# One merged closing norm, reordered by the transposes, and products made while the roots are taken

## What was changed

`after_experts` now serves both layers: in the second it stores the residual, takes the RMS factor, and its transposes write their columns in the plain order of rows; `norm_to_hT` is gone, and `project` reloads the residual. The modulation sums (`tail.add_up`) stand behind the last mix, and the transposes go in another order. In `Handover`, `gated` and `scaled` multiply by the gate and scale rows in instructions of their own, and `residual` and `modulate` are one instruction each. The gate sums (`gate_after`) stand between the transposes of tiles 1 and 2 in `by_tile`; in `window_projection` they stay between those of tiles 2 and 3. The small tables of `attention` move into the memory of a row. Cut to its core:

```diff
+        if i > NT and self.out is not None:
+            act.wait_ge(self.x_sq, t)
...
     def square_x(self, act, t):
         act.wait_ge(self.x_added, t + 1)
-        if t >= 2:
-            act.wait_ge(self.turned, t - 1)
-        self.k.nc.scalar.activation(self.xn[:, t % 2, :], self.k.x[:, t, :], ACT.Square, accum_out=self.sx[:, t:t + 1]).then_inc(self.x_sq, 1)
+        act.wait_ge(self.half_sq, (t if self.whole else NT + t) + 1)
+        self.k.nc.scalar.activation(self.junk[:].rearrange("p a n -> p (a n)"), self.k.x[:, t, :], ACT.Square,
+                                    accum_out=self.sx[:, t:t + 1]).then_inc(self.x_sq, 1)
         act.wait_ge(self.x_sq, t + 1)
         self.k.nc.scalar.activation(self.rx[:, t:t + 1], self.sx[:, t:t + 1], ACT.Sqrt, scale=1.0 / D, bias=self.eps[:]).then_inc(self.x_root, 1)
...
+    def gated(self, dve, t, link, a, b):
+        dve.wait_ge(self.y_out, (t if self.whole else NT + t) + 1)
+        if t >= 2 and self.out is not None:
+            dve.wait_ge(self.turned, t - 1)
+        link(self.k.nc.vector.tensor_tensor(self.xn[:, t % 2, a:b], self.y[:, t, a:b], self.gate[:, a:b], ALU.mult))
+
     def residual(self, dve, t, link):
-        V, y, x = self.k.nc.vector, self.y[:, t, :], self.k.x[:, t, :]
+        V, gated, x = self.k.nc.vector, self.xn[:, t % 2, :], self.k.x[:, t, :]
         dve.wait_ge(self.y_root, t + 1)
         link(V.reciprocal(self.ry[:, t:t + 1], self.ry[:, t:t + 1]))
-        link(V.scalar_tensor_tensor(y, y, self.ry[:, t:t + 1], self.gate, ALU.mult, ALU.mult))
-        V.tensor_tensor(x, x, y, ALU.add).then_inc(self.x_added, 1)
+        V.scalar_tensor_tensor(x, gated, self.ry[:, t:t + 1], x, ALU.mult, ALU.add).then_inc(self.x_added, 1)
+
+    def scaled(self, dve, t, link):
+        dve.wait_ge(self.x_added, t + 1)
+        if t == 0:
+            dve.wait_ge(self.row_out, 2)
+        link(self.k.nc.vector.tensor_tensor(self.xn[:, t % 2, :], self.k.x[:, t, :], self.scale[:], ALU.mult))
 
     def modulate(self, dve, t, link):
         V, xn = self.k.nc.vector, self.xn[:, t % 2, :]
         dve.wait_ge(self.x_root, t + 1)
-        if t == 0:
-            dve.wait_ge(self.row_out, 2)
         link(V.reciprocal(self.rx[:, t:t + 1], self.rx[:, t:t + 1]))
-        link(V.scalar_tensor_tensor(xn, self.k.x[:, t, :], self.rx[:, t:t + 1], self.scale[:], ALU.mult, ALU.mult))
-        V.tensor_tensor(xn, xn, self.shift[:], ALU.add).then_inc(self.in_made, 1)
+        V.scalar_tensor_tensor(xn, xn, self.rx[:, t:t + 1], self.shift[:], ALU.mult, ALU.add).then_inc(self.in_made, 1)
...
         hand.turn(pe, 1)
+        hand.gate_after(pe)
         hand.turn(pe, 2)
-        hand.gate_after(pe)
         hand.turn(pe, 3)
...
             k.nc.vector.tensor_tensor(yv, yv, hand.pair(t), ALU.add).then_inc(hand.y_out, 1)
         else:
             k.nc.vector.tensor_tensor(y[:, 512:D], y[:, 512:D], k.ps[:, 4 + t, :], ALU.add).then_inc(hand.y_out, 1)
+            hand.gated(dve, t, link, 512, D)
             hand.add_halves(dve, t)
+            hand.gated(dve, t, link, 0, 512)
+            return
+        hand.gated(dve, t, link, 0, D)
 
     if hand.out is None:
         for t in range(NT):
...
     sum_of(1)
     if hand.late_rows is not None:
         hand.scale_out(dve, hand.late_rows)
+    hand.scaled(dve, 0, link)
     hand.modulate(dve, 0, link)
     hand.residual(dve, 1, link)
+    hand.scaled(dve, 1, link)
     sum_of(2)
     hand.modulate(dve, 1, link)
     hand.low(dve, 0)
     hand.residual(dve, 2, link)
+    hand.scaled(dve, 2, link)
     sum_of(3)
     hand.modulate(dve, 2, link)
     hand.low(dve, 1)
     hand.residual(dve, 3, link)
+    hand.scaled(dve, 3, link)
...
-def norm_to_hT(k, out, rms, eps, scale, shift, affine=None, store=None, src=None, mod=None, router=None, ahead=None, reload=None):
...
-    turned = out is not None
+    last = store is not None
...
-            if turned:
-                tail.load(sp)
-                sp.wait_ge(mixed, NT)
-                k.load_ahead(sp, ahead)
-            sp.wait_ge(gb_landed, 32)
-            if store is not None:
-                for t in range(NT):
+            tail.load(sp)
+            if last:
+                for t in range(NT - 1):
                     sp.wait_ge(x_done, t + 1)
                     sp.dma_start(store[t], k.x[:, t, :]).then_inc(k.x_moved, 16)
+            sp.wait_ge(mixed, NT)
+            k.load_ahead(sp, ahead)
+            sp.wait_ge(gb_landed, 32)
+            if last:
+                sp.wait_ge(x_done, NT)
+                sp.dma_start(store[NT - 1], k.x[:, NT - 1, :]).then_inc(k.x_moved, 16)
...
-                if turned and t == 1:
-                    tail.add_up(pe)
-            if turned:
-                pe.wait_ge(var_y, NT)
-                pe.wait_ge(normed_y, NT)
-                pe.wait_ge(tail.mod_done, 1)
-                for t in range(NT):
-                    pe.wait_ge(normed_x, t + 1)
-                    for q in range(KD):
-                        mm = pe.transpose(k.ps[:, q, t * P:(t + 1) * P], xn(t)[:, q * P:(q + 1) * P], k.ident[:])
-                        if t == NT - 1:
-                            mm.then_inc(t_done, 1)
+            tail.add_up(pe)
+
+            def columns(q, t):
+                return k.ps[:, q, :].rearrange("p (i r) -> p i r", r=CLS)[:, :, t] if last else k.ps[:, q, t * P:(t + 1) * P]
+
+            def transposes(t, qs):
+                for q in qs:
+                    mm = pe.transpose(columns(q, t), xn(t)[:, q * P:(q + 1) * P], k.ident[:])
+                    if t == NT - 1:
+                        mm.then_inc(t_done, 1)
+
+            pe.wait_ge(var_y, NT - 1)
+            pe.wait_ge(normed_y, NT - 1)
+            for t in range(2):
+                pe.wait_ge(normed_x, t + 1)
+                transposes(t, (0, 1, 4, 5))
+            pe.wait_ge(var_y, NT)
+            pe.wait_ge(normed_y, NT)
+            for t in range(2):
+                transposes(t, (2, 3))
+            pe.wait_ge(normed_x, 3)
+            transposes(2, range(6))
+            pe.wait_ge(tail.mod_done, 1)
+            for t in range(3):
+                transposes(t, (6, 7))
+            pe.wait_ge(normed_x, NT)
+            transposes(NT - 1, range(KD))
+            if last:
+                pe.wait_ge(low_dve, 2)
+                for j in range(KD):
+                    mm = pe.matmul(k.ps[:, j // 4, (j % 4) * P:(j % 4 + 1) * P], k.mod[:, 16 + j:17 + j].to_broadcast([P, P]), k.ident[:],
+                                   start=True, stop=True)
+                mm.then_inc(gate_made, 1)
...
+                elif last:
+                    nc.scalar.activation(xn(t), k.x[:, t, :], ACT.Copy, scale=f).then_inc(normed_x, 1)
...
+                if r == 1 and last:
+                    v = var[:, 1, t:t + 1]
+                    link(V.scalar_tensor_tensor(v, mv[:, 1, t, 0:1], mv[:, 1, t, 0:1], mv[:, 1, t, 1:2], ALU.mult, ALU.add))
+                    V.tensor_scalar(v, v, RMS_EPS, None, ALU.add).then_inc(var_x, 1)
+                    return
...
-                if turned and t == NT - 1:
-                    tail.finish(dve, link)
-            if not turned:
-                return
+            tail.finish(dve, link)
...
-            after_experts(k, l, rows, wts, early, affine, store=last_store)
+            mod_b = A["mod_b_2"][0, 0]
+            after_experts(k, l, rows, wts, early, affine, (k.sums_2[0], mod_b, 24, k.mod, (8,), A["norm_gains_2"][0, 0:2]), hT,
+                          k.first_halves(A["e_w_in_2"][0].rearrange("(k p) n -> p k n", p=P), 3088, feature=True), store=last_store)
...
+                if u == 0 and x_back is not None:
+                    sp.wait_ge(k.x_moved, 16 * NT * 2)
+                    for t in range(NT):
+                        sp.dma_start(k.x[:, t, :], x_back[:, t, :]).then_inc(k.x_moved, 16)
...
-        norm_to_hT(k, hT, True, RMS_EPS, k.mod[:, 8:16], k.mod[:, 0:8], mod=modulation(0), ahead=first_weights(0),
-                   reload=mid.rearrange("(t p d) -> p t d", p=P, d=D))
+        h, hT = k.hT_held, k.hT
```

More of the change, by code:

```diff
@@ L259, in __init__ @@
     def __init__(self, nc, c, A, K):
-        self.nc, self.A, self.K = nc, A, K
+        self.nc, self.A, self.K, self.held = nc, A, K, c
         sb = lambda n, s: c.enter_context(on_chip(nc, fresh(n), s, F32))
@@ L645, in square_tile @@
         if t:
-            act.wait_ge(self.half_sq, t)
+            act.wait_ge(self.x_sq if self.out is not None else self.half_sq, t)
         self.k.nc.scalar.activation(self.junk[:].rearrange("p a n -> p (a n)"), self.y[:, t, :], ACT.Square,
@@ L1293, in logits @@
             pe.matmul(self.k.ps[0:N_EXP, 0, :], self.wp[a][:, q, :], hT[b][:, q, :], start=q == 0 and a + b == 0, stop=q == KD - 1 and a == 1)
-def norm_to_hT(k, out, rms, eps, scale, shift, affine=None, store=None, src=None, mod=None, router=None, ahead=None, reload=None):
[L1302 to L1324, removed]
-                for t in range(NT):
```

(156 more changed lines are left out.)

## The program it belongs to

```python
# first_block, per layer
    h = _layer_norm(x) * (1.0 + sc1) + sh1
    ...
    x = _layer_norm(DN_ALPHA * x + g2 * ffn, ln2_g[l], ln2_b[l])

# second_block, for each of four sublayers (a mixer and an MLP in each of two layers)
def sandwich(x, c_act, sublayer, g_pre, g_post, w_mod, b_mod):
    shift, scale, gate = jnp.split(c_act @ w_mod + b_mod, 3, axis=-1)
    h = rms_norm(x, g_pre) * (1 + scale[:, None]) + shift[:, None]
    return x + gate[:, None] * rms_norm(sublayer(h), g_post)
```

## Where the time went without the edit

| | before |
|---|---|
| median of three runs | 3378.7 us |
| the profiled execution's own time | 3376.58 us |
| its span | 3374.8 us |
| TensorE (PE) busy | 3090.6 us, 92% |
| VectorE (DVE) busy | 2209.7 us, 65% |
| ScalarE (ACT) busy | 1225.4 us, 36% |
| mean granted TensorE clock | 0.956 |

### Its profile

The page is one execution under the profiler, slowest core; times in us unless marked ns, Lnnn a source line. Parts: engine busy times, 40 slices in busy tenths (PEclk is TensorE's granted clock), DMA queues, the critical chain, the costliest instruction groups (busy, mean ns, idle before and its releaser), DMA issues. The chain is left out here.

```text
span 3374.8 us, 39239 instructions
## 1 busy us (share of the span) xinstructions
PE 3090.6 (92%) x14982; PEld 2508.7 (74%) x14982; DVE 2209.7 (65%) x3132; ACT 1225.4 (36%) x1661; POOL 390.0 (12%) x152
## 2 busy tenths in 40 slices
PE   6999989997999999998798899889999898889998
PEld 5878778775778878776586677768887786758887
DVE  7857676995766685997535565776665565564445
ACT  3344244673325324665225435321112322331112
POOL 0000001000000001000000000224442000014443
PEclk8999999998999998999799999989999898889999
DMA  8655527994843851998450052124432451113322
GB/s 304 227 197 187 204 98 269 395 407 162 296 143 129 290 176 75 374 396 315 179 181 30 26 180 82 63 87 150 149 128 72 148 190 66 57 51 100 99 99 75
DMA packets 284020, 578.63 MB, mean 171 GB/s; under 512 B 21209, under 2 KB 129425, under 8 KB 276940
## 3 DMA queue, kind: packets, MB, share of 16 engines
q1 hardware_dynamic: 272528, 535.39, 44.7%
q10 hardware_dynamic: 6716, 24.21, 1.8%
q0 software_dynamic: 4608, 16.78, 1.2%
HBM read 526.44 MB, written 76.62 MB: 179 GB/s over the span
## 5 line engine op out<-in xcount | busy, mean ns | idle before, releaser
L155 ACT CAST w_hi<-ring 128x2048 fp32r<-128x2048 f32 (+3 forms) x156 | 289.2, 1856 | 1116.7 <-PE ps L308 985.6
L308 PE MATMUL ps<-hT_hi,w_hi 128*128 128x512 f32 (+1 forms) x1256 | 493.5, 393 | 9.1 <-DVEq L3583 6.8
L308 PE MATMUL ps<-hT_lo,w_hi 128*128 128x512 f32 (+1 forms) x1256 | 491.9, 392 | 0.0
L162 POOL TENSOR_TENSOR w_lo<-ring,w_hi 128x2048 fp32r<-128x2048 f32 x64 | 306.7, 4793 | 889.0 <-ACTq L3531 514.2
L167 DVE TENSOR_TENSOR w_lo<-ring,w_hi 128x2048 fp32r<-128x2048 f32 (+3 forms) x104 | 227.1, 2187 | 191.3 <-ACT w_hi L155 190.7
L308 PE MATMUL ps<-hT_hi,w_lo 128*128 128x512 f32 (+1 forms) x1256 | 297.8, 389 | 0.0
L308 PEld LDWEIGHTS ps<-hT_hi,w_hi 128*128 128x128 f32 (+1 forms) x1256 | 237.2, 189 | 61.4 <-ACTq L3531 7.6
L308 PEld LDWEIGHTS ps<-hT_lo,w_hi 128*128 128x128 f32 (+1 forms) x1256 | 237.1, 189 | 50.1
L308 PEld LDWEIGHTS ps<-hT_hi,w_lo 128*128 128x128 f32 (+1 forms) x1256 | 234.9, 187 | 49.9 <-DVE w_lo L167 0.2
L308 PE MATMUL ps<-w_hi,hT_hi 128*128 128x512 f32 (+1 forms) x544 | 207.8, 384 | 0.0
L308 PE MATMUL ps<-w_hi,hT_lo 128*128 128x512 f32 (+1 forms) x544 | 207.0, 383 | 0.0
(11 more groups left out here) (698 smaller groups left out, 6367.7 us busy)
## 6 DMA issues: line engine op xcount, KB each, us to landing
ring<-in_mlp_w_dram SPq DMA_DIRECT2D x64, 1024.0 KB, 5.0
pieces<-in_w_ada_dram SPq DMA_DIRECT2D x96, 512.0 KB, 6.7
ring<-in_w_in_dram SPq DMA_DIRECT2D x36, 1024.0 KB, 7.2
pieces<-in_mod_w_dram SPq DMA_DIRECT2D x72, 512.0 KB, 5.0
raw_sep<-in_w_exp_down_dram SPq DMA_DIRECT2D x24, 1024.0 KB
ring<-in_e_w_in_dram SPq DMA_DIRECT2D x24, 1024.0 KB, 5.2
slots_x<-const_zeros_dram SPq DMA_DIRECT2D x2, 11776.0 KB, 45.6
raw_sep<-in_w_exp_gate_dram SPq DMA_DIRECT2D x46, 512.0 KB, 9.5
```

The costliest lines, as they stand in the source:

```text
L155: self.k.nc.scalar.copy(self.k.parts[0][:, i, 0:words], self.k.ring[:, i, 0:words]).then_inc(self.high, 1)
L162: self.k.nc.gpsimd.tensor_tensor(self.k.parts[1][:, i, 0:words], self.k.ring[:, i, 0:words], self.k.parts[0][:, i, 0:words].bitcast(F32), ...
L308: mm = pe.matmul(out, a if weight_left else b, b if weight_left else a, start=first and part == 0 and q == ks[0] and o == 0, stop=last and ...
```

## On the chip

Run time went down by 0.88%.

| | before | after |
|---|---|---|
| median | 3378.06 us | 3347.14 us |
| ratio, 95% interval | | 0.9912, 0.9898 to 0.9926 |
| the profiled execution's own time | 3376.58 us | 3350.53 us |
| its span | 3374.8 us | 3348.7 us |
| PE / DVE / ACT busy | 3090.6 / 2209.7 / 1225.4 us | 3088.7 / 2212.7 / 1226.0 us |

The kernel is 30.9 us faster by the medians, 25 to 34 us by the interval of the ratio. The engines' work is nearly the same: TensorE is busy for 1.9 us less and VectorE for 3.0 us more. What went is waiting, in the six stretches that the change touches.

What follows compares the result with a forecast made beforehand. VectorE's and ScalarE's chain was taken to pace six hand-overs, so savings pass through nearly whole: -18.5 - 6 - 5 - 3.5 - 1.3 - 1.2 = -35.5 us gives 3343.2 us; predicted 3344 us with a microsecond kept back, range 3334 to 3357 us.

Steps and rivals of the forecast that it cites:

- The second layer's close: Second layer's close merged, modelled on the first layer's: 34.3 - 13.7 - 2.1 = 18.5 us saved.
- The reload: Reload of the residual at the second layer's close: hidden behind the next projection, no cost counted.
- The first layer's close: Modulation sums moved from between mixes 1 and 2 to behind the last mix, into TensorE's idle time: 6 us saved.
- The tails: Hand-over tails: 5 us saved after even mixer, 3.5 after first MLP, 1.3 at kernel end, about 1.2 in window projection.
- two mechanisms: Hand-over tails: gate product fills VectorE's 1.55 us square wait; last transposes stop waiting behind 7.9 us gate sums.
- The feared ways to end slower: Gate sums hold third transposes 7.9 us in two tails; stores, reload, transposes cancel 18.5 us: about 3386 us, chance 0.02.

## Looking back

### Why the prediction was right, and which term missed

The forecast was 3344 us with a range of 3334 to 3357; measured 3347.14 us (ratio 0.9912, 0.9898 to 0.9926), 30.9 us faster where the terms summed to 35.5.

The main cause of the gain is that waiting was taken out of hand-overs in which VectorE's and ScalarE's chain sets the pace: in the profile, 13.2 us in the second layer's close, 6.6 us in the first's, and 11.0 us in the four tails, together 30.8 us. Among the waits taken out was one of 10.77 us in the second layer's close, behind the 48 small matmuls of the modulation sums (10.40 us), which now run while VectorE takes statistics. With the closes alone changed the kernel was at 0.9952 of the time before, with the hand-over part alone at 0.9967; the two multiply to 0.9919.

- The second layer's close, forecast at 18.5 us by taking the first layer's close as a model. This is the term that missed: 13.2 us. The steps compared, first statistics to first rounded block, gave 18.3 us. What the sum left out stands ahead of them. The merged close loads the 1.5 MB of modulation sums at its start, and these share the DMA engines with the gathers. Gathers landed 9.5 us after their issue instead of 6.2, TensorE sat idle 5.88 us instead of 2.42, its granted clock fell to 1.2 GHz, and the first statistics came 16.1 us after the first gather instead of 11.1. With the load of the sums held until the gathers had landed, the landing took 6.2 us again, the clock stayed at 2.4 GHz, and the close took 58.75 us instead of 63.3. The model had shown this cost before the change: in the first layer's close of the kernel before, whose gathers go beside 1.0 MB of such sums, they landed after 8.0 to 8.9 us, TensorE sat idle for 5.18 us and its first two mix matmuls took 2.07 us, so that the first statistics came 15.3 us after the first gather. The forecast took from this close only what follows its last statistics. Its list of what lay between the last statistics and the first rounded block (a store, a barrier, a reload, a second round of statistics) also left out the 10.40 us of the small matmuls; the sum did not suffer, as it went by the model and not by that list.
- The reload would be hidden behind the next projection: right. Without it the projection's 127 us did not change.
- The first layer's close, forecast at 6 us for moving the modulation sums behind the last mix: 6.6 us from its first statistics, 6.1 us from its first gather. With the sums put back between the mixes this close gave back 4.7 us, and the second, which has 48 such matmuls instead of 32, gave back 7.9 us. In that run the first close's small matmuls took 3.94 us instead of 4.45, partly at the full clock, as did the mix behind them, so that VectorE waited 4.61 us and not 6.28; that accounts for the rest. The new order of the transposes was worth 0.2 us.
- The tails, forecast at 5, 3.5, 1.2 and 1.3 us: 5.25, 3.6, 0.8 and 1.3 us. The forecast named two mechanisms, products in the time of the roots and gate sums out of the way of the last transposes, without parting them. With the gate sums alone put back the tail behind the even mixer lost nothing and the one behind the first MLP 3.2 of its 3.6 us; in the first the sums ran partly at the full clock, in the second wholly at the lower one. So that the sum came out right does not show the mechanisms right tail by tail: how the gain divides between them depends on the clock in these few microseconds, and that was not parted.
- The feared ways to end slower did not come: the gate sums never held up the third transposes in the tails where they moved (these waited 1.53 us after the even mixer and 2.57 us after the first MLP, with the sums done, for VectorE's product), and stores and reload did not pile up.

What stays open is how much of the distance between two runs is the clock. The changed kernel's runs lay between 3344.37 and 3350.53 us. The spans of the two profiled executions differ by 26.1 us and not by 30.8: in the changed kernel's profile the even mixer ahead of its tail was 7.2 us longer than in the one before, at about the same waits. It was longer than there in every other profile too: by 3.9 us with the hand-over part alone, which leaves both closes as before, by 3.9 us without the reload, by 4.2 us with the sums loaded late, and by 6.6 to 7.1 us in the rest. So no part of the change can be named for it. Part of it lies in these windows of about the same work, the kernel before first. The columns are the window, its length, busy time and count of TensorE's matmuls and weight loads, VectorE, ScalarE and GpSimd, the granted clock, the share of the DMA engines and their GB/s.

```profile
2100.00:2130.00 30.00, 24.77 (x185) 21.68 (x183) 23.57 (x41) 15.13 (x39) 19.40 (x20) 1.00 0.20 71
```

```profile
2081.00:2112.00 31.00, 26.79 (x173) 24.38 (x172) 21.62 (x37) 13.12 (x38) 18.88 (x19) 0.83 0.19 68
```

The granted clock was 1.00 in the one and 0.83 in the other. Why it was not the same for about the same matmuls wasn't tried, so single profiles are compared by stretch, and only the stretches that the change touches are counted.

### What to carry to other kernels

When two stages are merged, the forecast has to follow their loads as well as their steps: what the second stage loaded at its own start now stands beside the first stage's most urgent transfers. Hold such a load until those have landed if there is time before its first use; here that was worth 4.6 us of a 63 us stretch. A stage that already has the merged form is a good model, if it is read from its own start and not only from the step where the two forms part. In a chain of small results between engines, a product that needs no root belongs in the time of the root, and TensorE work that nobody waits for yet belongs where TensorE is idle anyway, not ahead of a result that somebody does wait for.

### What the runs showed of the hardware

- Eight indirect gathers, each of 128 rows of 1024 words, landed after about 6.2 us at the median, and after 9.0 to 9.5 us beside a 1.5 MB load from another engine's queue, in the second close of each of the five kernels that have the two together; beside 1.0 MB, in the first close of the kernels before and after, it was 8.4 us at the median.
- The small sums, matmuls with one column and weights of their own, cost TensorE far more than their columns: 48 of them took 10.40 us at a granted clock of 0.50, and 6.99 and 7.85 us at a mean of 0.80 and 0.69; 32 took 3.94 and 4.45 us. At best that is 0.12 to 0.15 us for one column, where the float32 matmuls of the mixes, with 512 columns, follow each other every 0.43 us at the full clock.
- An idle time of 5.18 or 5.88 us before the mixes was followed by matmuls at the lower clock (two in 2.07 us), one of 2.35, 2.42 or 3.19 us was not (1.12 to 1.13 us).
